# Cached latent attention: turned keys and turned probabilities share one ring of four banks

**Profiler page.** The page is one execution under the profiler, slowest core; times in us unless marked ns, Lnnn a source line. Parts: engine busy times, 40 slices in busy tenths (PEclk is TensorE's granted clock), DMA queues, the critical chain, the costliest instruction groups (busy, mean ns, idle before and its releaser), DMA issues.

```text
span 2039.7 us, 34792 instructions
## 1 busy us (share of the span) xinstructions
PE 1937.2 (95%) x13367; PEld 1746.7 (86%) x13367; DVE 796.0 (39%) x1749; ACT 482.2 (24%) x1006; POOL 729.4 (36%) x496
## 2 busy tenths in 40 slices
PE   7899989998998997798999999999999999999897
PEld 6887789998645665577999999999999999999897
DVE  4244112222526664375645532122112212255564
ACT  4232122232315553264112110001001000122222
POOL 4312113221004201010666565356436534566431
PEclk9999989999999999799999999999999999999899
DMA  6333365551002005502531331232133113311202
GB/s 214 97 106 111 126 211 172 167 167 69 11 0 76 9 1 179 135 2 93 170 98 52 114 134 50 84 124 93 42 120 138 52 41 124 134 42 42 81 24 85
DMA packets 180157, 193.40 MB, mean 95 GB/s; under 512 B 11579, under 2 KB 152731, under 8 KB 179267
## 3 DMA queue, kind: packets, MB, share of 16 engines
q1 hardware_dynamic: 162786, 161.85, 24.8%
q10 hardware_dynamic: 14816, 28.12, 3.9%
q0 software_dynamic: 2432, 1.74, 0.3%
HBM read 161.13 MB, written 63.97 MB: 110 GB/s over the span
## 4 chain that ended last, share of the span: by engine, by line
PE 50%; DMA 1%; POOL 1%; DVE 1%; issue 0%; ACT 0%; POOLq 0%; DVEq 0%; ACTq 0%
PE bank L639 16%; PE bank L640 16%; PE bank L641 16%; DMA f_gates<-gate_d 1%; PE bank L2252 0%; PE bank L2254 0%; DMA out_y_prompt<-y_nat 0%; PE bank L2253 0%; PE bank L2291 0%; DVE f_diag L2309 0%; PE bank L2281 0%; POOL wu_lo_tail L2147 0%; PE bank L2328 0%; POOL wu_hi_tail L2145 0%; POOL a_lo L2157 0%
## 5 line engine op out<-in xcount | busy, mean ns | idle before, releaser
L639 PE MATMUL bank<-h_hi,wu_hi_tail 128*128 128x352 f32 x960 | 311.4, 324 | 3.4 <-POOL wu_lo_tail L2147 3.4
L641 PE MATMUL bank<-h_hi,wu_lo_tail 128*128 128x352 f32 x960 | 308.8, 322 | 0.0
L640 PE MATMUL bank<-h_lo,wu_hi_tail 128*128 128x352 f32 x960 | 308.8, 322 | 0.0
L2145 POOL TENSOR_TENSOR wu_hi_tail<-w_stage_tail,ones 128x1024 fp32r<-128x1024 f32 x88 | 169.2, 1923 | 274.7 <-PE bank L641 162.1
L639 PE MATMUL bank<-a_hi,wu_hi_tail 128*128 128x352 f32 x768 | 247.7, 323 | 0.0
L640 PE MATMUL bank<-a_lo,wu_hi_tail 128*128 128x352 f32 x768 | 246.1, 320 | 0.0
L641 PE MATMUL bank<-a_hi,wu_lo_tail 128*128 128x352 f32 x768 | 245.9, 320 | 0.0
L2147 POOL TENSOR_TENSOR wu_lo_tail<-w_stage_tail,wu_hi_tail 128x1024 fp32r<-128x1024 f32 x88 | 219.7, 2497 | 6.9
L2102 ACT ACTIVATE a_hi<-f_hg 128x352 f32 x96 | 47.9, 499 | 602.8 <-DVE f_hg L2208 602.8
L639 PEld LDWEIGHTS bank<-h_hi,wu_hi_tail 128*128 128x128 f32 x960 | 181.1, 189 | 3.7 <-issue 3.7
L640 PEld LDWEIGHTS bank<-h_lo,wu_hi_tail 128*128 128x128 f32 x960 | 181.3, 189 | 0.0
(11 more groups left out here) (301 smaller groups left out, 3676.6 us busy)
## 6 DMA issues: line engine op xcount, KB each, us to landing
w_stage_tail<-in_w_up SPq DMA_DIRECT2D x32, 512.0 KB, 4.0
w_stage_tail<-in_w_down SPq DMA_DIRECT2D x32, 512.0 KB, 3.8
gate_d<-gate_out ACTq DMA_DIRECT2D x16, 528.0 KB, 3.2
f_gates<-gate_d ACTq DMA_DIRECT2D x24, 352.0 KB, 3.1
w_stage_gates<-in_w_in SPq DMA_DIRECT2D x16, 512.0 KB, 6.7
ws_ring<-in_cache_win_k SPq DMA_DIRECT2D x8, 1024.0 KB, 6.1
ws_ring<-in_cache_win_v SPq DMA_DIRECT2D x8, 1024.0 KB, 6.6
ls_keys<-in_cache_ckv SPq DMA_DIRECT2D x64, 128.0 KB, 2.3
```

The source lines that it names most:

```text
L639: pe.matmul(out, w, a, start=n == 0, stop=False)
L640: pe.matmul(out, w, b, start=False, stop=False)
L641: last = pe.matmul(out, v, a, start=False, stop=n == len(ks) - 1)
L2145: pool.tensor_tensor(g.wu_hi[:, j], g.w_stage[:, j], one, ALU.mult).then_inc(g.w_hi, 1)
```

**Starting point.**

- median of 3 runs: 2041.18 us (2041.18 to 2044.29)
- profiled execution: its own time, its span: 2041.55 us, 2039.7 us
- mean granted TensorE clock: 0.976 of full
- busy over the span: TensorE 95%, VectorE 39%, ScalarE 24%, GpSimd 36%
- stage of the cached latent attention: from 772.17 us to about 836 us of the span
- TensorE in 775 to 791 us, 16.00 us long: busy 13.05 us, granted clock 1.00
- TensorE in 791 to 803 us, 12.00 us long: busy 8.74 us, granted clock 0.86
- TensorE in 803 to 815 us, 12.00 us long: busy 10.44 us, granted clock 1.00
- TensorE in 815 to 832 us, 17.00 us long: busy 12.74 us, granted clock 0.80

**Reference program.**

```python
def mla_sample(q_nope, q_pe, ckv_ext, kpe_ext, w_uk, w_uv):
    t = q_nope.shape[1]
    l = ckv_ext.shape[1]
    scale = (B_NOPE_DIM + B_ROPE_DIM) ** -0.5
    q_lat = jnp.einsum('nthe,che->nthc', q_nope, w_uk)
    s = (jnp.einsum('nthc,nkc->nhtk', q_lat, ckv_ext, preferred_element_type=jnp.float32)
         + jnp.einsum('nthr,nkr->nhtk', q_pe, kpe_ext, preferred_element_type=jnp.float32)) * scale
    qpos = l - t + jnp.arange(t)
    p, _ = masked_softmax(s, jnp.arange(l)[None, :] <= qpos[:, None])
    o_lat = jnp.einsum('nhtk,nkc->nthc', p.astype(ckv_ext.dtype), ckv_ext, preferred_element_type=jnp.float32)
    return jnp.einsum('nthc,che->nthe', o_lat.astype(w_uv.dtype), w_uv)
...
    ckv_past = cache_ckv[i][page_table].reshape(n_dec, past_len, B_KV_LORA)     # (8, 1024, 256)
    kpe_past = cache_kpe[i][page_table].reshape(n_dec, past_len, B_ROPE_DIM)    # (8, 1024, 32)
```

**Modification.** The groups of turned keys and the two halves of the turned probabilities of each batch are numbered in one sequence, in the order in which TensorE makes them (`base` and `probs_at`), and number n goes to bank 3 + n % 4. TensorE waits for the copy of number n - 4 where it waited for that of n - 2. Even numbers are copied by ScalarE, odd ones by VectorE, as before. The turned probabilities of the four new tokens get a copy and a semaphore of their own, and the last projection of the stage, which writes banks 5 and 6, waits for the copies of the ring.

```diff
--- before.py
+++ after.py
@@ -1667,12 +1667,16 @@
     top = room("ls_top", [P, 2, 4])
     room = Room(nc, g.room_b + 3 * (NT - 1) * H * E // 2 * BYTES, ahead.start)
     q_pad = room("ls_q_pad", [P, RES, NSEQ, NS])
-    (mask_in, v_new_in, pad_set, pad_in, k_full, s_full, s_got, e_done, inv_done, pt_full, pt_low, pt_high,
+    (mask_in, v_new_in, pad_set, pad_in, k_full, s_full, s_got, e_done, inv_done, pt_full, new_got,
      o_full, o_taken, ot_full, ot_got, uv_full, o_hi_s) = map(sem, (
          "mask_in", "v_new_in", "pad_set", "pad_in", "k_full", "s_full", "s_got", "e_done", "inv_done", "pt_full",
-         "pt_low", "pt_high", "o_full", "o_taken", "ot_full", "ot_got", "uv_full", "o_hi"))
+         "new_got", "o_full", "o_taken", "ot_full", "ot_got", "uv_full", "o_hi"))
     k_got = [sem(f"k_got{odd}") for odd in range(2)]
     groups = NPAGE // 2 + 1
+    base = [groups * s + (2 if s >= 6 else 0) for s in range(NSEQ)]
+    probs_at = [6 * groups, NSEQ * groups + 2]
+    ring = lambda n: 3 + n % 4
+    done = lambda n, odd: len(range(odd, n, 2))
     rows = lambda s: slice(NS * (s % BATCH), NS * (s % BATCH + 1))
     batch = lambda b: range(BATCH * b, BATCH * (b + 1))
 
@@ -1681,15 +1685,24 @@
         if s >= BATCH:
             eng.wait_ge(s_full, s // BATCH)
         for q in range(groups):
-            n = s * groups + q
+            n = base[s] + q
             if n % 2 != odd:
                 continue
             eng.wait_ge(k_full, n + 1)
-            src = g.bank[:, 3 + odd, :]
+            src = g.bank[:, ring(n), :]
             if q < groups - 1:
                 copy(key_t[:, s % BATCH, :, 2 * q * P:2 * (q + 1) * P], src.rearrange("p (k c) -> p k c", k=2)).then_inc(k_got[odd], 1)
             else:
                 copy(rope_t[:, s % BATCH, :, :].rearrange("p a c -> p (a c)"), src[:, :2 * P]).then_inc(k_got[odd], 1)
+
+    def take_probs(copy, eng, b, odd):
+
+        half = (odd - probs_at[b]) % 2
+        n = probs_at[b] + half
+        eng.wait_ge(k_full, n + 1)
+        if b >= 1:
+            eng.wait_ge(o_full, b)
+        copy(prob_t[:, 4 * half:4 * half + 4, :].rearrange("p a b -> p (a b)"), g.bank[:, ring(n), :]).then_inc(k_got[odd], 1)
 
     with nc.Block() as block:
 
@@ -1716,32 +1729,31 @@
             def turn_keys(s):
 
                 for q in range(groups):
-                    n = s * groups + q
+                    n = base[s] + q
                     if q == 0:
                         pe.wait_ge(ahead.k_in[s], 16 * NPAGE)
                     if n == groups - 1:
                         pe.wait_ge(ahead.rope_in, 16 * NSEQ * NPAGE)
-                    if n >= 2:
-                        pe.wait_ge(k_got[n % 2], n // 2)
+                    if n >= 4:
+                        pe.wait_ge(k_got[n % 2], n // 2 - 1)
                     if q < groups - 1:
                         for k in range(2):
                             for a in range(2):
                                 at = (2 * k + a) * P
-                                last = pe.transpose(g.bank[:, 3 + n % 2, at:at + P], keys[s][:, 2 * q + a, k * P:(k + 1) * P], g.ident[:, :])
+                                last = pe.transpose(g.bank[:, ring(n), at:at + P], keys[s][:, 2 * q + a, k * P:(k + 1) * P], g.ident[:, :])
                     else:
                         for a in range(2):
-                            last = pe.transpose(g.bank[:, 3 + n % 2, a * P:(a + 1) * P], rope[s // BATCH][:, s % BATCH, a, :], g.ident[:, :])
+                            last = pe.transpose(g.bank[:, ring(n), a * P:(a + 1) * P], rope[s // BATCH][:, s % BATCH, a, :], g.ident[:, :])
                     last.then_inc(k_full, 1)
 
             def scores(b):
-                done = groups * BATCH * (b + 1) // 2
                 for odd in range(2):
-                    pe.wait_ge(k_got[odd], done)
+                    pe.wait_ge(k_got[odd], done(base[BATCH * (b + 1) - 1] + groups, odd))
                 if b == 0:
                     pe.wait_ge(pad_in, 16 * RES)
                 else:
                     pe.wait_ge(s_got, b)
-                    pe.wait_ge(pt_high, b)
+                    pe.wait_ge(new_got, b)
                 latent = lambda k, s: g.ql_t[:, k, s].rearrange("p h t -> p (h t)")
                 for c in range(2):
                     for k in range(2):
@@ -1764,18 +1776,19 @@
 
             def turn_probs(b):
                 pe.wait_ge(e_done, b + 1)
-                if b >= 1:
-                    pe.wait_ge(pt_low, b)
-                    pe.wait_ge(pt_high, b)
-                for n in range(NPAGE):
-                    last = pe.transpose(g.bank[:, 5 + n // 4, n % 4 * P:(n % 4 + 1) * P], prob[:, n * P:(n + 1) * P], g.ident[:, :])
-                    if n == 3:
-                        last.then_inc(pt_full, 1)
+                for half in range(2):
+                    n = probs_at[b] + half
+                    pe.wait_ge(k_got[n % 2], n // 2 - 1)
+                    for a in range(4):
+                        at = (4 * half + a) * P
+                        last = pe.transpose(g.bank[:, ring(n), a * P:(a + 1) * P], prob[:, at:at + P], g.ident[:, :])
+                    last.then_inc(k_full, 1)
                 pe.transpose(g.bank[:TDEC, 2, P:2 * P], prob[:, PAST:], g.ident[:, :]).then_inc(pt_full, 1)
 
             def values(b):
-                pe.wait_ge(pt_low, b + 1)
-                pe.wait_ge(pt_high, b + 1)
+                for odd in range(2):
+                    pe.wait_ge(k_got[odd], done(probs_at[b] + 2, odd))
+                pe.wait_ge(new_got, b + 1)
                 pe.wait_ge(v_new_in, 16 * (b + 1))
                 if b >= 1:
                     pe.wait_ge(ot_got, b)
@@ -1807,6 +1820,8 @@
             values(1)
             turn_result(1)
             pe.wait_ge(ot_got, 2)
+            for odd in range(2):
+                pe.wait_ge(k_got[odd], done(probs_at[1] + 2, odd))
             for h in range(H):
                 lo = E * (h % 2)
                 for c in range(2):
@@ -1823,29 +1838,23 @@
                 act.activation(prob[:, :], prob[:, :], ACT.Exp, scale=-1.0, bias=top[:, b, 0:1],
                                accum_out=top[:, b, 2:3]).then_inc(e_done, 1)
 
-            def take_probs(b):
-                act.wait_ge(pt_full, 2 * b + 1)
-                if b >= 1:
-                    act.wait_ge(o_full, b)
-                copy(prob_t[:, :4, :].rearrange("p a b -> p (a b)"), g.bank[:, 5, :]).then_inc(pt_low, 1)
-
             for s in batch(0):
                 take_keys(copy, act, s, 0)
             exponent(0)
             take_keys(copy, act, 4, 0)
             take_keys(copy, act, 5, 0)
-            take_probs(0)
+            take_probs(copy, act, 0, 0)
             take_keys(copy, act, 6, 0)
             take_keys(copy, act, 7, 0)
             exponent(1)
-            take_probs(1)
+            take_probs(copy, act, 1, 0)
 
         @block.vector
         def _(dve):
             def largest(b):
                 dve.wait_ge(s_full, b + 1)
                 if b >= 1:
-                    dve.wait_ge(pt_full, 2 * b)
+                    dve.wait_ge(pt_full, b)
                 dve.tensor_tensor_reduce(out=prob[:, :], in0=g.bank[:, 0:3, :].rearrange("p a b -> p (a b)")[:, :PAST + TDEC],
                                          in1=mask[:, :], scale=-1.0, scalar=-FLOOR, op0=ALU.add, op1=ALU.min,
                                          accum_out=top[:, b, 0:1]).then_inc(s_got, 1)
@@ -1854,12 +1863,9 @@
                 dve.wait_ge(e_done, b + 1)
                 dve.reciprocal(top[:, b, 3:4], top[:, b, 2:3]).then_inc(inv_done, 1)
 
-            def take_probs(b):
-                dve.wait_ge(pt_full, 2 * b + 2)
-                if b >= 1:
-                    dve.wait_ge(o_full, b)
-                dve.tensor_copy(prob_t[:, 4:NPAGE, :].rearrange("p a b -> p (a b)"), g.bank[:, 6, :])
-                dve.tensor_copy(prob_t[:TDEC, NPAGE, :], g.bank[:TDEC, 2, P:2 * P]).then_inc(pt_high, 1)
+            def take_new(b):
+                dve.wait_ge(pt_full, b + 1)
+                dve.tensor_copy(prob_t[:TDEC, NPAGE, :], g.bank[:TDEC, 2, P:2 * P]).then_inc(new_got, 1)
 
             def take_values(b):
                 dve.wait_ge(o_full, b + 1)
@@ -1880,14 +1886,16 @@
             take_keys(dve.tensor_copy, dve, 4, 1)
             take_keys(dve.tensor_copy, dve, 5, 1)
             invert(0)
-            take_probs(0)
+            take_probs(dve.tensor_copy, dve, 0, 1)
+            take_new(0)
             take_keys(dve.tensor_copy, dve, 6, 1)
             take_values(0)
             take_keys(dve.tensor_copy, dve, 7, 1)
             take_result(0)
             largest(1)
             invert(1)
-            take_probs(1)
+            take_probs(dve.tensor_copy, dve, 1, 1)
+            take_new(1)
             take_values(1)
             take_result(1)
             dve.wait_ge(uv_full, 1)
```

**Predicted.** TensorE was taken as the stage's path. Savings of 1.0 (sequence 3), 2.9 (4 and 5), 2.2 (6 and 7) and 0.2 us (second probabilities) sum to 6.3; less 1.1 for the clock, 5.2 us: 2036.0 us, range 2032 to 2040.

**Outcome.** Change in run time: -0.35%.

| | before | after |
|---|---|---|
| median of 8 runs | 2041.18 us (2039.36 to 2044.29) | 2034.18 us (2030.9 to 2040.84) |
| ratio after / before | | 0.9965, 95% interval 0.9951 to 0.9979 |
| profiled execution: its own time, its span | 2041.55 us, 2039.7 us | 2034.28 us, 2032.5 us |
| busy over the span: TensorE, VectorE, ScalarE | 1937.2, 796.0, 482.2 us | 1932.3, 793.0, 482.3 us |
| stage, from the first turned key to the next stage's first transpose | 63.91 us | 57.02 us |

The change saves 7.0 us by the medians and 7.2 us between the two profiled spans, of which 6.9 us lie in the stage that was changed. What comes after it takes the same time. The runs of one kernel spread by more than this (the changed one from 2030.9 to 2040.84 us), so the whole times are compared by medians and by the interval of their ratio.

A forecast was written before the change was run, and what follows sets the result against it.

The forecast's parts named there:

- The pace of the keys: Turning keys: with four banks TensorE is the limit, about 0.9 us a pair instead of 1.44; sequences 6, 7 save 1.1 us each.
- Sequences 4 and 5: Keys turned beside the softmax: 9.5 us before; four banks save 1.9 us at half clock to 3.9 at full, 2.9 counted.
- The early sequences give nothing: Sequences 0 to 2 end some 3 us earlier, but sequence 3 waits for its keys' transfer, so those become idle time.
- The low clock in that idle stretch: About 4 us idle before sequence 3 could cost it and the scores 1 to 2 us; 1.1 us taken off.
- The way to the other side: Clock falls in both gaps, stays low through scores and into next stages, eating all 6 us: about 2046 us; slower 0.08.
- The second probabilities: Turned probabilities of the second batch, late in the stage: 0.2 us saved.
- The later stages pass the gain on: Stages after the changed one: the next starts when TensorE is done, so they should pass the saving on.

**Why the prediction was right.**

The forecast was 2036.0 us (2032 to 2040), faster by over 0.2% at 0.63; measured were 2034.18 us against 2041.18 us, 0.35% less. The sum of the steps was 6.3 us less 1.1 us for the clock.

**The main cause.** With two banks TensorE could turn only two groups of keys ahead of the copies. Its worst stop was at sequences 4 and 5, whose keys are turned while VectorE and ScalarE are in the softmax of the first batch: it stood for 2.44 us and then ran at low clock. With four banks these two sequences take 5.43 us instead of 9.47 us, 4.0 of the 6.9 us that the stage lost. Running four ahead only there, and two ahead elsewhere, gives the same 5.44 us; with two banks and everything else of the change kept, they take 9.75 us and the kernel 2040.38 us, the time of before within its interval. With two banks and TensorE kept busy through the wait by transposes that nobody reads (one run), the sequences took 8.59 us at full clock. So some 0.9 us of the 4.0 us is the clock (1.2 us if counted from the 9.75 us), and the rest is depth.

**The pace of the keys** (forecast 1.1 us for each of sequences 6 and 7): right, 1.00 and 1.21 us. With two banks a pair of groups needs 1.44 us, the copies of 0.60 and 0.69 us being waited for in turn; with four it needs the 0.86 us of its weight loads, and the copies keep up. The copies did not slow down for having both engines and TensorE in the banks at once: the 16 key copies of each engine take 0.596 us (ScalarE) and 0.691 us (VectorE) in the mean, both before and after. The Trainium skill, PSUM — Partial Sum Buffer, Specifications (TRN2), quotes that ScalarE and VectorE can access the banks in parallel at full bandwidth while they don't collide in one; these durations agree.

**Sequences 4 and 5** (forecast 1.9 to 3.9 us saved, 2.9 taken): mechanism right, size too small. The upper end held, as the clock stayed full behind the wait that was left (1.57 us; 0.20 us for two loads and 1.78 us for 16). Halfway between the two clocks was the wrong middle, and this 1.1 us is most of the miss.

**The early sequences give nothing** (forecast: sequences 0 to 2 hit the wait for the keys of sequence 3, and their 3 us become idle time): right. TensorE waits 4.00 us for that transfer instead of 0.83. With sequence 3 turned from keys that were already there, the scores (then those of other keys) started 8.62 us after the stage's first transpose instead of 14.20 us, and the kernel took 2028.82 us.

**The low clock in that idle stretch** (forecast: sequence 3 gives 1.0 us, the clock takes 1.1 us back): mechanism right, its price too low. Sequence 3 took 4.32 us to the scores, against 3.86 us before. When sequences 0 to 2 were slowed to the old pace, so that no idle stretch arose, it took 2.77 us. So faster turning is worth 1.1 us there and the low clock costs 1.55 us, which leaves sequence 3 0.5 us worse off. That the part still came out even (14.20 against 14.25 us) was luck as far as the runs show: the keys came 9.88 us after the stage's start in this one profile and 10.39 us in the one before. The way to the other side that the prediction named, a low clock in both gaps that lasts through the scores, did not come: the clock was low in the first gap only, and full in the scores (5.62 us, against 5.61 before). With three banks it did reach the scores, which took 6.25 us. The Trainium skill, TensorE: Matmul & The Clock Gate, What's actually happening, names two states of the clock, 1.2 and 2.4 GHz, that go by how busy TensorE has just been; the two durations of the 16 loads, 3.28 and 1.78 us, agree with a factor of nearly two.

**The second probabilities** (forecast 0.2 us, as VectorE no longer waits for the new tokens' turn): hidden in the profile of after. From their first weight load to the first values it took 2.79 us after and 2.38 us before, because the eight transposes ran at lower clock (1.30 us for eight loads against 0.86). In four of the experiments' kernels, in which VectorE does not wait for that turn either and the eight loads went at full clock, it took 2.18 to 2.20 us, 0.2 us less than before. How much of that is the missing wait stays open, as in the profile of before the transpose of the new tokens ran slower (0.42 us against 0.27). The whole last part of the stage, from that first weight load on, was 0.6 us shorter after, by a clock of 0.75 against 0.65. That is put down to chance, with one profile of each kernel: the two-bank kernel got the same 13.42 us, and the others between 11.93 and 13.89 us.

**The later stages pass the gain on**: right, 1203.5 us against 1203.6 us.

Of the distance between 7.0 us measured and 5.2 us forecast, sequences 4 and 5 are 1.1 us, the last part 0.4 us (0.6 us, with 0.2 us forecast), and the early part 0.15 us, where the dearer clock was paid for by the earlier keys. The rest is below what the medians resolve. So about half a microsecond of the gain is luck of the clock in the last part, and another half the luck of the keys. What sets the clock at the end of the stage was not tried.

**What to carry to other kernels.**

A ring of banks needs to cover two things: the even pace (here 1.44 us from the first transpose into a bank to its release, against 0.43 us of work for a group, so three to four banks) and the longest time in which the copying engines are at something else. The second was worth more here (4.0 us, against 2.2 us for the pace of sequences 6 and 7); look for the place where the producer's work lies beside a long instruction of its consumers. Three banks already gave most of it: 6.68 us for sequences 4 and 5, and 2034.15 us for the kernel. And before counting a faster producer's gain, look for its next wait: here the sequences ahead of a transfer gained nothing, and arriving early lowered the clock for the work behind it.

**What the runs showed of the hardware.**

Idle time of TensorE had a price beyond itself. After 4.00 us and 3.58 us of waiting for keys the next 16 weight loads took 3.28 and 3.27 us instead of 1.78 us. After 2.44 us of waiting, in the kernel before and in the one with two banks, eight loads took 1.34 and 1.50 us instead of 0.86 us, and with the same wait filled by 20 transposes that nobody read they took 0.86 us. After 2.00 us (three banks) and 1.57 us (all with four deep at that place) the loads went at full clock. After the wait of 2.72 us for the second exponential it went either way: eight loads took 0.86 us in five profiles, and 1.17, 1.30 and 1.56 us in the other three. Behind a second wait of 1.3 to 1.5 us, for the copies of the probabilities, the first of the second values ran at the lower level in all eight profiles (granted clock 0.50, in one 0.55), for 2.6 us in the kernel whose last part was the shortest (11.93 us) and for 5.1 and 6.0 us in the two where it was the longest (14.04 and 13.89 us).

Slowing TensorE down in front of a wait that it could not shorten made the stretch 0.8 us shorter (13.38 against 14.20 us), since its clock was then full when the keys came.
